# Turning the gated attention outputs by DMA from ScalarE's queue in place of TensorE, in a hybrid attention and convolution layer

## What was changed

The transposes leave TensorE's list, and with them their PSUM bank. At `mt` ScalarE now waits for the gated block itself and issues four DMA transposes of 128x128 bf16 from MA into MTA. Four new semaphores, one for each block of a window, take their ends; `oa` and the `ma` two blocks later wait on them.

```diff
 PE_ORDER = """
     rb@4 cv0@0 sc02@6 cv1@1 sc10@6 cv2@2 sc11@6 sb0@0 sb1 cv3@3 k@4 pv00@5 oa0@2 v@4 ob0 pv01@5
-    gl0@1 oa1@2 tr0@5 gl1@4 ob1 sc12@6 gv0@1 oa2@2 gv1@4 pv10@5 ob2 sc20@6 pv11@5 gl2@1 sc21@6 gv2@4
-    tr1@5 sc22@6 ss0@2 gl3@3 sc30@6 gv3@1 pv20@5 sb2 ss1 ss2 sc31@6 sb3 ga0@4 pv21@5 sc32@6 ss3 q0@3
-    ga1@1 oa3@2 tr2@5 q1@0 ob3 pv30@5 q2@4 lnm@0 lnr@1 ga2@4 q3@2 pv31@5 ga3@3 gc0@2 sc00+1@6 tr3@5
+    gl0@1 oa1@2  gl1@4 ob1 sc12@6 gv0@1 oa2@2 gv1@4 pv10@5 ob2 sc20@6 pv11@5 gl2@1 sc21@6 gv2@4
+     sc22@6 ss0@2 gl3@3 sc30@6 gv3@1 pv20@5 sb2 ss1 ss2 sc31@6 sb3 ga0@4 pv21@5 sc32@6 ss3 q0@3
+    ga1@1 oa3@2  q1@0 ob3 pv30@5 q2@4 lnm@0 lnr@1 ga2@4 q3@2 pv31@5 ga3@3 gc0@2 sc00+1@6 
     gc1@4 gc2@2 gc3@3 sc01+1@6
...
+        s_tx = [sem("tx%d" % i) for i in range(4)]
...
-                elif kind == "tr":
-                    i = ix[0]
-                    P = room(stage)
-                    t.wait_ge(s_ma, 8 * x + 2 * i + 2)
-                    Tv = P.bitcast(BF16)
-                    for c in range(4):
-                        m = t.transpose(Tv[:, c * 128:(c + 1) * 128], MA[:, i % 2, c * 128:(c + 1) * 128], identb[:])
-                    m.then_inc(full[use[stage][0]], 1)
...
                     if half == 0:
-                        released(t, ("tr", x, ix))
+                        t.wait_ge(s_tx[i], 64 * (x + 1))
...
                         filled(a, ("oa", x - 1, ix))
-                    P = filled(a, ("tr", x, ix))
-                    a.activation(out=MTA[:, :, i * 128:(i + 1) * 128],
-                                 in_=P.bitcast(BF16)[:, 0:512].rearrange("p (c q) -> p c q", c=4),
-                                 func=AF.Copy).then_inc(release(("tr", x, ix)), 1)
+                    a.wait_ge(s_ma, 8 * x + 2 * i + 2)
+                    for c in range(4):
+                        a.dma_start_transpose(out=MTA[:, c, i * 128:(i + 1) * 128],
+                                              in_=MA[:, i % 2, c * 128:(c + 1) * 128]).then_inc(s_tx[i], 16)
...
-                        filled(g, ("tr", wz, (iz,)))
+                        g.wait_ge(s_tx[iz], 64 * (wz + 1))
```

## The computation

```python
def hybrid_layer(x, norm_g, w_in, sink, dw_w, dw_b, ln_g, ln_b, w_out):
    h = rms_norm(x, norm_g)
    proj = h @ w_in                                   # 1024 -> 2816
    q, k, v, g_attn, u_conv, g_conv = jnp.split(proj, SPLITS, axis=-1)
    attn = windowed_gqa(q, k, v, sink)                # |t-s| <= 128, blocks of 128 queries
    conv = conformer_conv(u_conv, dw_w, dw_b, ln_g, ln_b)
    mix = jnp.concatenate([attn * jax.nn.silu(g_attn),
                           conv * jax.nn.silu(g_conv)], axis=-1)
    return x + mix @ w_out                            # 512 + 512 -> 1024
y = rms_norm(hybrid_layer(x, ...), final_g)
```

## Baseline

| | before |
|---|---|
| time, median of 3 | 1250.12 us (1249.95 to 1250.3) |
| the profiled execution | 1249.86 us, span 1248.3 us |
| PE busy in the span | 1160.7 us, 93% |
| DVE, ACT, POOL busy | 854.8, 701.4, 283.2 us |
| window 600 to 678 us: PE, ACT busy | 77.26 and 47.22 of 78.00 us |
| mean granted clock, slowest core | 0.984 |
| mean busy share of DMA, 600 to 678 us | 0.38 |
| transposes on PE (L472) | 256, in 64 groups of four |
| copies into MTA on ACT (L629) | 64, mean 593 ns |

### One profiled run, no edit

The page is one execution under the profiler, slowest core; times in us unless marked ns, Lnnn a source line. Parts: engine busy times, 40 slices in busy tenths (PEclk is TensorE's granted clock), DMA queues, the critical chain, the costliest instruction groups (busy, mean ns, idle before and its releaser), DMA issues.

```text
span 1248.3 us, 28711 instructions; the slowest of 8 cores (1244.0 to 1248.3 us)
## 1 busy us (share of the span) xinstructions
PE 1160.7 (93%) x9548; PEld 554.5 (44%) x9548; DVE 854.8 (68%) x1610; ACT 701.4 (56%) x1029; POOL 283.2 (23%) x410
## 2 busy tenths in 40 slices
PE   1999999999999999999999999999999999999745
PEld 0444444444444444444444444444444444444322
DVE  4545767769586767869586776859586776958473
ACT  3436555657565574656565565756556465645531
POOL 4001131313122221312222131312213131222221
PEclk9999999999999999999999999999999999999968
DMA  8982435353353535333453535334453534324222
GB/s 199 201 151 69 106 104 138 103 142 98 121 122 125 134 102 151 107 119 91 142 133 117 125 102 150 99 121 114 136 135 99 148 102 122 87 85 123 69 68 102
DMA packets 61488, 148.61 MB, mean 119 GB/s; under 512 B 7456, under 2 KB 40480, under 8 KB 59168
## 3 DMA queue, kind: packets, MB, share of 16 engines
q1 hardware_dynamic: 59328, 138.90, 38.4%
q0 software_dynamic: 2016, 7.87, 4.0%
HBM read 85.66 MB, written 33.55 MB: 96 GB/s over the span
## 4 chain that ended last, share of the span: by engine, by line
PE 81%; DVE 7%; issue 6%; POOL 3%; DMA 2%; ACT 1%; DVEq 0%; SPq 0%; POOLq 0%; ACTq 0%
PE ps L382 36%; PE ps L516 17%; PE ps L483 9%; PE ps L433 5%; PE ps L452 4%; PE ps L463 3%; PE ps L424 2%; DVE sb_T L865 2%; POOL sb_MA L951 1%; PE ps L472 1%; PE ps L495 1%; PE ps L390 1%; DVE sb_XTOK L890 1%; POOL sb_MTC L942 1%; DVE sb_T L877 1%
## 5 line engine op out<-in xcount | busy, mean ns | idle before, releaser
L382 PE MATMUL ps<-sb_XN,sb_Wp 128*128 128x512 bf16 x2176 | 510.2, 380 | 0.0
L382 PEld LDWEIGHTS ps<-sb_XN,sb_Wp 128*128 128x128 bf16 x2176 | 199.5, 98 | 237.2 <-issue 24.3
L617 ACT ACTIVATE sb_PT<-ps 128x1024 bf16<-128x1024 f32 x188 | 191.5, 1018 | 110.4 <-PE ps L452 109.0
L777 DVE TENSOR_TENSOR sb_PT<-sb_PT,sb_ET 128x1024 bf16<-128x1024 bf16 x192 | 142.9, 762 | 75.8 <-ACT sb_PT L617 75.8
L951 POOL TENSOR_TENSOR sb_MA<-sb_TO,sb_SGA 128x256 bf16<-128x256 f32 x128 | 96.0, 750 | 375.7 <-DVE sb_TO L791 371.2
L884 DVE TENSOR_TENSOR sb_XTOK<-ps,sb_XTOK 128x1024 f32<-128x1024 f32 x64 | 78.2, 1223 | 109.1 <-PE ps L516 106.4
L516 PE MATMUL ps<-sb_Wo,sb_MTA 128*128 128x512 bf16 x512 | 134.8, 387 | 15.2 <-DVE sb_XTOK L884 7.7
L516 PE MATMUL ps<-sb_Wo,sb_MTC 128*128 128x512 bf16 x512 | 134.0, 385 | 0.0
L433 PE MATMUL ps<-sb_Wp,sb_XN 128*128 128x512 bf16 x512 | 121.6, 381 | 5.5 <-ACT sb_QT L589 5.5
L483 PE MATMUL ps<-sb_R,sb_DG 128*32 128x512 bf16 x2048 | 122.3, 380 | 0.0
L890 DVE SCALAR_TENSOR_TENSOR sb_XTOK<-sb_XTOK,sb_SS,sb_fgb 128x1024 f32<-128x1024 f32 x64 | 82.0, 1281 | 48.2 <-POOL sb_SS L960 48.1
(11 more groups left out here) (91 smaller groups left out, 1370.7 us busy)
## 6 DMA issues: line engine op xcount, KB each, us to landing
sb_R<-sb_HB SPq DMA_DIRECT2D x256, 135.0 KB, 3.2
sb_XTOK<-xtok SPq DMA_DIRECT2D x64, 512.0 KB, 4.0
y<-sb_XTOK SPq DMA_DIRECT2D x64, 512.0 KB, 2.7
sb_XT<-xT SPq DMA_DIRECT2D x15, 2048.0 KB, 9.8
sb_Wp<-w_in POOLq DMA_DIRECT2D x9, 512.0 KB, 24.9
sb_XT<-xT SPq DMA_DIRECT2D x4, 512.0 KB, 7.4
sb_R<-xT SPq DMA_DIRECT2D x1, 2048.0 KB, 14.9
sb_Wo<-w_out POOLq DMA_DIRECT2D x4, 512.0 KB, 25.7
```

The lines of the kernel that those rows point to most:

```text
L382: m = t.matmul(P, lhsT=weight(kc, c0, 128), rhs=xn_of(stage[1], kc, x0, 512), start=(kc == 0), stop=(kc == KC - 1))
L617: a.activation(out=PT[:, i % 2, kb, :, :], in_=PSA[:, b:b + 2, :], func=AF.Exp, scale=0.125, bias=kbias[:, kcol:kcol + 1] if edge else 0.0 ...
L777: v.tensor_tensor(out=PT[:, i % 2, kb, :, :], in0=PT[:, i % 2, kb, :, :], in1=ET[:, kb, :, :], op=ALU.mult).then_inc(s_pt, 1)
```

## Timing with the edit

Change in run time: +11.4%.

The kernel with DMA transposes from ScalarE's queue takes 1392.48 us, median of four (1391.12 to 1394.1), against 1250.12 us: a ratio of 1.1139, 95% interval 1.1117 to 1.1161. It is 142 us slower. Now and then a run of any of these kernels falls into a slower state, with a lower clock on a die, and such runs (one of the kernel before at 1419.97 us, one each in two of the experiments) are left out of all times here.

What follows compares the result with a forecast made beforehand. TensorE was taken to bound the kernel, busy 77.26 of 78.00 us in a middle window. From 1250 us, a gain of 21 and a ScalarE cost of 10 gave near 1238 us, range 1222 to 1300.

Steps and rivals of the forecast that it cites:

- the cost of ScalarE's issuing: Four DMA issues per block, less a 0.58 us copy, delay ScalarE's exponentials; about 10 us was to reach TensorE.
- price of an issue: On ScalarE, four issues per block take 1.3 to 2.7 us, 0.7 to 2.1 us more than the copy they replace.
- The share that reaches TensorE: ScalarE idles 31 us of a 78 us window, so a tenth to a fifth reaches TensorE through late exponentials.
- The gain: On TensorE, transposes and waits for the gated block leave: at most 28 us, about 21 us with half the wait kept.
- 14 us of transposes: On TensorE, each block's transpose group between output projection and next projection takes 0.22 us; 64 x 0.22 = 14 us leave.
- The 14.2 us that TensorE had waited for the gated block: Waits before TensorE's transposes, in 17 places; half counted as kept, since scores, gates and roots are still needed.
- The landing: Transposes land a large part of a window ahead of the output projection and should not show.
- The strongest way to the other side: Issues cost ScalarE as much as shifted copies or more; half of 134 us reaches TensorE, near 1290 us; slower overall 0.38.

## Looking back

### Why the prediction was wrong

**The measured outcome has one main cause: ScalarE issues 256 DMA transposes at a median of 1.265 us each, and everything behind them in its list waits.** Issued from SyncE's queue, the same 256 transposes, at 1.202 us each and landing in 2.9 us, left the kernel at 1240.26 us, where from ScalarE's queue it took 1392.48 us. With neither transposes on TensorE nor DMA, only an untransposed ScalarE copy, it took 1242.68 us, against 1250.35 us before. So taking the transposes from TensorE gains 7.7 us (with the copy), and ScalarE's issuing costs 149.8 us against that.

**Step that failed: the cost of ScalarE's issuing, put at about 10 us, which measured 149.8 us.** It was a price of an issue times the share of it that reaches TensorE, and both were too low. The forecast bounded the price by plain copies seen on SyncE's queue, 0.33 to 0.68 us, so 1.3 to 2.7 us for four. Plain copies from ScalarE's queue do cost that, 0.622 us. A transpose is another kind of instruction and costs 1.265 us, four 5.1 us. The rows that set the bound were of another operation, and should have widened the range, not closed it. The price alone does not make the miss: a fifth of the true 284 us, the forecast's largest share, would have given 1250 - 21 + 57 = 1286 us.

- The Trainium skill, in "VectorE: DVE Perf Modes", section "The three transpose paths", gives 1309 ns for a 128x128 bf16 transpose by DMA. The traces show a like number, 1.265 us, as the time that the issuing queue is held, and 2.6 us from issue to landing.
- "DMA: Bandwidth & Descriptors" of the Trainium skill, section "Issuing engines are not separate DMA queues", says that the time to initiate a DMA on the sequencer "is usually small relative to the DMA itself". Here it isn't, 1.265 us against 2.6 us, and which engine issues decides 152 us of 1392.

**The share that reaches TensorE: just above its upper end at the assumed price, far off beyond it.** The forecast let a tenth to a fifth of ScalarE's added time through. Against the ScalarE copy of 0.622 us per block, four plain DMA copies from ScalarE's queue, of 0.622 us each as well, add 64 x (4 x 0.622 - 0.622) = 119 us of queue time by the medians, and that kernel, at 1267.41 us, lost 24.7 us: 21%. Transposes add 64 x (4 x 1.265 - 0.622) = 284 us, and it lost 149.8 us: 53%. Of the last 165 us, 125 us arrived, three quarters. The waits of ScalarE behind its own issues say the same: 58.8 us with plain copies, out of 159 us of issuing, and 249.5 us with transposes, out of 324 us. Some 75 to 100 us hid in both, 1.2 to 1.6 us per block, and the rest was waited for. That the hidden part is what fits into pieces of the 31 us that ScalarE idles in a window is argued and was not measured; a fixed share, taken from idle time summed over a window, misses it either way. Even with plain copies, so at the assumed price, the kernel was 1.35% slower than before: 24.7 us of cost met 7.7 us of gain, where the forecast had set 10 against 21.

**The gain: 8 to 10 us, not 21.** The gain was 7.7 us where ScalarE keeps a copy and 10.1 us with the transposes on SyncE's queue. The forecast's 14 us of transposes did leave TensorE's busy time, which fell by 12.2 us with the untransposed copy. The 14.2 us that TensorE had waited for the gated block left as a row, and the time was not gained: TensorE's idle time went from 87.6 to 93.0 us, in waits for a gate, for exponentials and for the last convolution block. Of the 14.2 us, 8.9 us were three waits at the end of the program, where the wait for that last block grew from 6.4 to 11.4 us. The forecast counted half of the 14.2 us as gained; none was.

**The landing: right.** The forecast held that the landings come long before the output projection reads them and would not show. No wait of TensorE or GpSimd in the changed kernel names them, and from SyncE's queue they take longer (2.9 us against 2.6) in a kernel that is faster than the one before.

**The strongest way to the other side named the mechanism,** that late exponentials behind in-order issues would hold TensorE, but at 1290 us: its issue was 0.68 us, half of the true one, and its share a half, where 53% was measured. With the measured 284 us and 7.7 us its half would have come to 1250 - 8 + 142 = 1384 us, near the 1392.48 us. So of its terms it was above all the price that failed.

**Where the time lies on TensorE.** Core 4 has complete traces both in the run with the untransposed copy and in the changed kernel. Its busy times and the convolution's matmuls with the copy:

```profile
PE 1145.8 (92%) x9292; PEld 538.7 (43%) x9292; DVE 853.8 (69%) x1610; ACT 702.7 (57%) x1029; POOL 281.7 (23%) x410
...
L476 PE MATMUL ps<-sb_R,sb_DG 128*32 128x512 bf16 x2048 | 122.3, 380 | 0.0
```

And in the changed kernel:

```profile
PE 1183.2 (85%) x9292; PEld 549.7 (40%) x9292; DVE 853.4 (61%) x1610; ACT 665.1 (48%) x965; POOL 290.0 (21%) x410
...
L476 PE MATMUL ps<-sb_R,sb_DG 128*32 128x512 bf16 x2048 | 140.4, 422 | 0.0
```

The spans of this core, 1239.0 and 1389.9 us, differ by 150.9 us: idle time rose by 206.7 - 93.2 = 113.5 us and busy time by 37.4 us, though both do the same matmuls. The busy part goes with the clock, whose mean on this core fell from 0.983 to 0.956: the convolution's 2048 matmuls average 422 ns where they took 380, which is 18.1 of the 37.4 us. In one place on the slowest core TensorE did nothing for 2.4 us, and the granted clock averaged 0.56 over the next 3.5 us. The Trainium skill, "TensorE: Matmul & The Clock Gate", Part 1, says that the throttled state is the default and activity releases it; the trace agrees, with 0.56 behind the gap and 1.00 after that.

### What to carry to other kernels

Here a DMA was not free for the engine that issued it. Price the issue by the same kind of instruction, multiply it by the number of issues, and put the block of time into the engine's list, where it delays all that stands behind it. Put it on the queue of an engine that has the time for it; here SyncE's queue turned a loss of 11.4% into a gain of 0.8%. And a wait removed from a saturated engine is gained only as far as no other wait ends just behind it.

### What was not expected of the hardware

- A DMA transpose of 128x128 bf16 held the issuing queue for 1.1 us at least and 1.2 to 1.27 us in the median on both queues tried, about twice a plain copy of the same block (0.47 and 0.62 us).
- The length of an issue varies, and why is open. In the changed kernel four transposes took 6.54 us from 700.05 us, with one at 2.42 us, while SyncE issued its shifted copies and the DMA engines were full (share 1.05), and 5.05 us from 716.75 us without those copies (share 0.43). A second issuing queue is not needed for a long one: with all transposes on SyncE's queue, where ScalarE issued nothing, one took 2.54 us.
- Issuing runs ahead: ScalarE's queue began a transpose at 747.12 us, while the square that started at 746.91 and took 1.04 us was still running.
